# One-hots of the second route moved behind the top-k, and the norm of the query stage taken by token

## The chip, the cores and the metric

The kernel runs on one core of one Trainium2 chip. The metric is device time in microseconds (us); lower is better. The time before is 3706.23 us, the median of three runs (3695.01 to 3707.44). The profile comes from one more execution, which took 3707.92 us.

## The reference

Two layers of a diffusion backbone work on 256 latent tokens and 256 context tokens of width 1024. Each layer has a token mixer (attention, an SSD branch and an mLSTM branch, merged and projected) and then a PEER channel mixer with 16384 experts. The change touches the PEER part alone:

```
h2 = rmsnorm(x, norm2_g[l]) * (1.0 + sc2) + sh2
q = (xb @ w_q).reshape(PEER_BLOCK, PEER_HEADS, 2, PEER_QDIM // 2)
s = einsum('thpd,hpkd->thpk', q, subkeys)
s1, i1 = top_k(s[:, :, 0], 16);  s2, i2 = top_k(s[:, :, 1], 16)
cand, cidx = all sums s1 + s2, all indices i1 * 128 + i2
sc, pos = top_k(cand, 16);  idx = take_along_axis(cidx, pos)
g = softmax(sc)
act = gelu(einsum('thkd,td->thk', u[idx], xb))
out = einsum('thk,thkd->td', g * act, v[idx])
```

Layer 0 does it for the context tokens and for the latent tokens, layer 1 for the latent tokens only.

## The kernel before, in words

The kernel does not gather experts. It computes the activation of every expert for every token, multiplies it with a gate matrix that is zero for experts not chosen, and multiplies the result with all of v. u and v stream through in 128 chunks of 512 KB each; a chunk is split on chip into a high part (ScalarE, function `hi`) and a rest (VectorE, `lo`), each in two halves, and TensorE multiplies with both parts (`dots` for u, `sums` for v).

There are three passes: the context tokens of layer 0, the latent tokens of layer 0, the latent tokens of layer 1. A pass is: 16 query chunks (`w`, the weights of the query projection, each followed by a product with its keys, `key_scores`), then 128 `u` chunks, then 32 groups of gate products. The `v` chunks of the first pass run between the `u` chunks of the second, one each in turn; this second pass is called the double pass here, the first and the third the single passes. In a single pass a chunk is 16 matmuls, in the double pass a pair of chunks is 40.

SyncE issues all the DMAs in program order. Function `chunk` loads a chunk into one of four slots, so it waits until TensorE has finished the chunk four places earlier: four `u` chunks in a single pass, two pairs in the double pass.

While `u` chunks run, VectorE does the top-k in small steps, one step a chunk (`rank`): the first 128 tokens at chunks 3 to 49, the second 128 tokens at chunks 50 to 96. After each half the chosen indices are turned by TensorE (`route`, at chunks 56 and 104). From them VectorE makes 32 one-hot blocks a pass (`one_hot2`, 8 tokens each, bfloat16, 256 KB), for the second of the two sub-key indices. The list `MAKE_AT` says at which chunk each is made and `STORE_AT` at which chunk SyncE stores it to DRAM (`keep_hot2`). The blocks go into a ring of four: block g waits until block g - 4 has been stored. A store waits until its block is made and until the store before it has landed. Before, the first 16 blocks are made at every second chunk from 60 on, the other 16 at chunks 107 to 122, and each is stored five chunks later. The loaded-back blocks are needed in the gate products, after the last chunk.

At the start of the first and third pass there is no other work beside the norm. ScalarE squares the residual (`squares`), TensorE adds the squares over the features with a matrix of ones (`norm_sums`, eight fp32 products with 256 columns), VectorE makes mean plus epsilon (`variance`), ScalarE takes the root (`deviation`), VectorE the reciprocal over 128x256 elements (`inverse`). Then for each of eight feature blocks VectorE multiplies with the reciprocal root (`normal`), ScalarE applies scale and shift twice, once rounded into `h2hi` and once in full (`modulated`), and VectorE subtracts the two (`h2_low`). The first query chunk takes each block as it comes, then the second query chunk runs. For the double pass the same functions are called between the gate products of the pass before.

Of the kernel before, what the change touches and what calls it, by code (L numbers as in the profile page):

```python
# [17 lines left out]
F32 = mybir.dt.float32  # L18
# [7 lines left out]
P = 128  # L26
D = 1024
# [99 lines left out]
def write_program(nc, x_in, c_in, wmod_in, win_in, wsm_in, wbr_in, wout_in, wq_in, sub_in, u_in, v_in,  # L127
# [3 lines left out]
    with ExitStack() as ctx:  # L131
# [353 lines left out]

        RANK_AT, EXP_AT, ROUTE_AT = 3, (37, 86), (56, 104)
        HALF_GROUPS = GROUPS // 2
        MAKE_AT = [60 + 2 * g for g in range(HALF_GROUPS)] + [107 + g for g in range(HALF_GROUPS)]
        STORE_AT = [m + 5 for m in MAKE_AT]
        hot2_kept = {pp: nc.dram_tensor(f"hot2_kept{pp[0]}{pp[1]}", (GROUPS, P, GROUP * P), BF16, kind="Internal").ap()  # L490
                     for l_ in range(DEPTH) for pp in passes(l_)}

# [12 lines left out]
        def _(sp):  # L505
# [38 lines left out]
            for l in layers:  # L544
# [9 lines left out]
                for pp in passes(l):  # L554
                    ahead = 0
                    if before:
                        ahead = 4
                        for j in range(ahead):
                            chunk(("w", pp, j))
                        sp.wait_ge(*at("hot2", before, GROUPS - 1))  # L560
                        sp.wait_ge(*at("ssd_xd", "hot1", before, GROUPS - 1))
                    else:
                        for ahead in (2, 4):
                            sp.wait_ge(*at("mix", l, ahead - 1))
                            for j in (ahead - 2, ahead - 1):
                                chunk(("w", pp, j))
                        sp.wait_ge(*at("mix", l, KB - 1))
                    sp.dma_start(keys[:, :, :], sub_in[l]).then_inc(*inc("keys_in", pp, by=16))
                    for j in range(ahead, WQ):
                        chunk(("w", pp, j))  # L570
                    for c in range(CHUNKS):
                        if before:
                            chunk(("v", before, c))
                        chunk(("u", pp, c))
                        if c in STORE_AT:
                            keep_hot2(pp, STORE_AT.index(c))
                    for g in range(5):
# [24 lines left out]
        def _(pe):  # L602
# [21 lines left out]
            def mm(o, l_, r, first=True, last=True):  # L624
                return pe.matmul(o, l_, r, start=first, stop=last)  # L625
# [6 lines left out]
            def mm3(o, w, x, first, last):  # L632

                mm(o, w[0], x[0], first, False)
                mm(o, w[0], x[1], False, False)
                return mm(o, w[1], x[0], False, last)

            mod_bank = [None]

# [30 lines left out]
            for l in layers:  # L670
# [417 lines left out]
                def norm_sums(pp, b):  # L1088
# [3 lines left out]
                        i = mm(b[:, 0:SEQ], ones, h2T[:, k, :], k == 0, k == KB - 1)  # L1092
                    i.then_inc(*inc("ss2", pp))

                def dots(n, q, low_at, read_at, fresh=None):

                    pe.wait_ge(cnt.sem("u_read"), read_at)
# [224 lines left out]
        def _(act):  # L1322
            def fn(o, i_, f, **kw_):
                return act.activation(o, i_, f, **kw_)  # L1324
# [24 lines left out]
            for l in layers:  # L1349
# [339 lines left out]
                def deviation(pp):  # L1689

                    act.wait_ge(*at("ss2_read", pp))
                    fn(rstd2, rstd2, ACT.Sqrt).then_inc(*inc("std2", pp))

                def hi(key):

# [63 lines left out]
                for pp in passes(l):  # L1759
                    if before is None:  # L1760
                        squares(pp, 0, KB - 2, (l,))
                        for j in range(2):
                            hi(("w", pp, j))
                        squares(pp, KB - 2, KB, (l,))
                        deviation(pp)
# [98 lines left out]
        def _(dve):  # L1864
# [42 lines left out]
            for l in layers:  # L1907
# [468 lines left out]
                def variance(pp):  # L2376

                    b = bank("ss2", pp)
                    dve.tensor_scalar(rstd2, b[:, 0:SEQ], 1.0 / D, EPS, ALU.mult, ALU.add
                                      ).then_inc(*inc("ss2_read", pp))  # L2380
                    dve.wait_ge(*at("ss2_read", pp))

                def inverse(pp):

                    dve.wait_ge(*at("std2", pp))
                    link(dve.reciprocal(rstd2, rstd2))

                def normal(pp, k):

                    tok = slice(pp[1] * SEQ, (pp[1] + 1) * SEQ)  # L2390
                    tt(h2T[:, k, :], XT[:, k, tok], rstd2, ALU.mult).then_inc(*inc("xn2", pp, k))

                def h2_low(pp, k):

                    dve.wait_ge(*at("h2hi", pp, k))
# [151 lines left out]
                before = None  # L2547
                for pp in passes(l):
                    if before is None:
                        variance(pp)  # L2550
                        inverse(pp)
                        for k in range(KB + 2):
                            if k < KB:
                                normal(pp, k)
                            if k >= 2:
                                h2_low(pp, k - 2)
                    for j in range(WQ):
# [11 lines left out]
                    for c in range(CHUNKS):  # L2569
# [225 lines left out]
```

## Time and profile before

| what | before |
|---|---|
| time, median of three runs | 3706.23 us |
| time of the profiled execution | 3707.92 us |
| its span on the core | 3706.1 us |
| TensorE matmul busy | 3580.2 us, 97% |
| VectorE busy | 2688.2 us, 73% |
| ScalarE busy | 1948.8 us, 53% |
| DMA, mean over the span | 167 GB/s |

The span is the time from the first to the last instruction of the program; the rest of the profiled execution's time lies around it. A busy share is a mean over stages that have different limits, so the stages are read one by one: a window of the trace, with how many matmuls of a kind it holds, gives the time that a chunk takes there. In the trace, `high` and `low` are the two parts of a chunk, `hot_made` is the ring of one-hot blocks, `hot_kept` their place in DRAM, `h_pair` the normed activations in two parts, and L1878 is the helper of all two-operand VectorE operations. PE is TensorE, PEld its weight loads, DVE is VectorE, ACT is ScalarE, SPq is SyncE's queue.

### The profile page before, as it was taken

To read this page: it belongs to the slowest core of one execution; us is meant where nothing else is said; L and a number is where in the kernel's file an instruction comes from. 1 tells how busy PE (TensorE), PEld (TensorE's weight loads), DVE (VectorE), ACT (ScalarE), POOL (GpSimd) and SP (SyncE) were. 2 spreads that over 40 slices of the span, in tenths; PEclk is the share of its full clock that TensorE was granted. 3 is DMA by queue.
4 is the path that set the end of the run, shared out by engine and by line. 5 is a ranking of instruction groups with operands and counts; after the bars stand their busy time and mean duration, and the time that the engine had idled before them with its cause. 6 is when DMAs were issued, how large, how long until landed. Compare 5 with 4: busy or idle time off the path is not lost.

```text
span 3706.1 us, 61475 instructions
## 1 busy us (share of the span) xinstructions
PE 3580.2 (97%) x22710; PEld 3119.2 (84%) x22710; DVE 2688.2 (73%) x5607; ACT 1948.8 (53%) x3730; POOL 181.4 (5%) x134
## 2 busy tenths in 40 slices
PE   7999999999999999999999999999899999999999
PEld 5886787888888899999988888888698887888888
DVE  4548733599967688888767776775765899786666
ACT  3345522566666555555556544534454666674443
POOL 0002000000004000000003100000100000050000
PEclk9999999999999999999999999999999999999999
DMA  5223222466777566667677666633044566745665
GB/s 206 80 69 127 96 93 95 129 182 186 212 226 240 165 186 184 186 197 209 195 206 234 189 188 199 203 118 114 10 162 137 176 187 203 223 154 174 185 186 170
DMA packets 169962, 618.73 MB, mean 167 GB/s; under 512 B 18992, under 2 KB 20528, under 8 KB 158000
## 3 DMA queue, kind: packets, MB, share of 16 engines
q1 hardware_dynamic: 169776, 616.51, 53.3%
q8 instruction: 86, 1.41, 0.2%
q14 instruction: 100, 0.82, 0.1%
HBM read 590.22 MB, written 26.21 MB: 166 GB/s over the span
## 4 chain that ended last, share of the span: by engine, by line
PE 81%; DVE 14%; ACT 2%; issue 1%; DMA 1%; SPq 0%; DVEq 0%; ACTq 0%
PE ps L625 52%; PE ps L1122 13%; PE ps L1140 9%; PE ps L1124 6%; DVE low L1878 4%; DVE arena L1878 3%; ACT arena L1324 1%; DMA hot_kept<-hot_made 1%; DVE hot_made L1878 1%; DVE arena L2430 0%; DVE arena L2421 0%; DVE ring_low L1878 0%; DVE arena L2423 0%; DMA ring<-wmod_in 0%; PE ps L864 0%
## 5 line engine op out<-in xcount | busy, mean ns | idle before, releaser
L1324 ACT ACTIVATE high<-ring 128x512 fp32r<-128x512 f32 x1632 | 1026.8, 632 | 1034.6 <-PE ps L625 468.7
L625 PE MATMUL ps<-h_pair,high 128*128 128x512 f32 x3456 | 1241.6, 399 | 25.8 <-DVE low L1878 14.0
L1878 DVE TENSOR_TENSOR low<-ring,high 128x512 fp32r<-128x512 f32 x1632 | 1072.0, 690 | 229.0 <-ACT high L1324 219.2
L625 PE MATMUL ps<-h_pair,low 128*128 128x256 f32 x3456 | 978.8, 283 | 0.0
L625 PEld LDWEIGHTS ps<-h_pair,high 128*128 128x128 f32 x3456 | 653.4, 189 | 188.4 <-DVE low L1878 29.3
L1122 PE MATMUL ps<-wt,high 128*128 128x512 f32 x2016 | 710.3, 398 | 5.7 <-DVE low L1878 5.7
L625 PEld LDWEIGHTS ps<-h_pair,low 128*128 128x128 f32 x3456 | 654.6, 189 | 0.0
L1124 PE MATMUL ps<-wt,low 128*128 128x256 f32 x2016 | 564.5, 280 | 0.0
L1324 ACT ACTIVATE arena<-ps 128x256 f32<-128x256 f32 (+2 forms) x659 | 275.5, 428 | 388.1 <-PE ps L625 334.8
L1122 PEld LDWEIGHTS ps<-wt,high 128*128 128x128 f32 x2016 | 380.1, 189 | 98.5 <-issue 3.0
L1878 DVE TENSOR_TENSOR arena<-ps,arena 128x256 f32<-128x256 f32 (+3 forms) x606 | 337.8, 561 | 77.1 <-PE ps L625 67.8
L625 PE MATMUL ps<-arena 128*128 128x128 f32 (+7 forms) x2536 | 358.0, 314 | 27.2 <-ACT arena L1324 15.9
L1140 PE MATMUL ps<-wt,high 128*128 128x256 f32 x2048 | 375.5, 284 | 6.3 <-DVE low L1878 6.0
L1124 PEld LDWEIGHTS ps<-wt,low 128*128 128x128 f32 x2016 | 381.4, 189 | 0.0
L625 PEld LDWEIGHTS ps<-arena 128*128 128x128 f32 (+2 forms) x2536 | 290.6, 192 | 81.6 <-issue 53.1
L1140 PEld LDWEIGHTS ps<-wt,high 128*128 128x128 f32 x2048 | 318.8, 191 | 15.1 <-DVE low L1878 8.2
L1140 PE MATMUL ps<-wt,low 128*128 128x256 f32 x1024 | 289.8, 283 | 0.0
L2479 DVE TENSOR_SCALAR wt<-arena 128x256 fp32r<-128x256 f32 x384 | 111.9, 291 | 202.3 <-PE ps L1124 200.6
L2661 POOL TENSOR_TENSOR arena<-hot_found,ring 128x768 f32<-128x768 bf16 x96 | 143.7, 1499 | 2199.6 <-DMA hot_kept<-hot_made 2085.0
L625 PE MATMUL ps<-x_high,ring_low 128*128 128x512 f32 (+1 forms) x672 | 237.4, 353 | 0.0
L1324 ACT ACTIVATE arena<-arena 128x256 f32<-128x256 f32 (+3 forms) x520 | 209.5, 421 | 49.6 <-DVE arena L1878 23.6
L1140 PEld LDWEIGHTS ps<-wt,low 128*128 128x128 f32 x1024 | 196.0, 191 | 0.0
(204 smaller groups left out, 4279.0 us busy)
## 6 DMA issues: line engine op xcount, KB each, us to landing
ring<-u_in SPq DMA_DIRECT2D x384, 512.0 KB, 3.7
ring<-v_in SPq DMA_DIRECT2D x384, 512.0 KB, 3.6
ring<-win_in SPq DMA_DIRECT2D x54, 1024.0 KB, 4.9
ring<-wmod_in SPq DMA_DIRECT2D x24, 1024.0 KB, 5.0
ring<-wq_in SPq DMA_DIRECT2D x48, 512.0 KB, 3.7
hot_kept<-hot_made SPq DMA_DIRECT2D x96, 256.0 KB, 4.4
ring<-wmod_in SPq DMA_DIRECT2D x48, 512.0 KB, 5.0
hot_later<-hot_kept SPq DMA_DIRECT2D x90, 256.0 KB, 3.9
```

Of the source, the lines that this page charges most:

```text
L625: return pe.matmul(o, l_, r, start=first, stop=last)
L1122: pe.matmul(ps[j], w_hi[:, k, :], wt[:, v % 2, :, :].rearrange("p a b -> p (a b)"), start=first, stop=False, skip_group_check=True)
L1124: i = pe.matmul(ps[j][:, 0:SEQ], w_lo[:, k, :], wt[:, v % 2, 0, :], start=False, stop=False, skip_group_check=True)
L1140: i = pe.matmul(o, w[:, k, :], wt[:, v % 2, b, :], start=first and j % 2 == 0 and w is w_hi and b == 0, stop=False, skip_group_check=True)
L1324: return act.activation(o, i_, f, **kw_)
L1878: return dve.tensor_tensor(o, a, b, op)
L2479: link(dve.tensor_scalar(wt[:, v % 2, 0, :], A[:, c, :], 1.0, None, ALU.mult))
L2661: return pool.tensor_tensor(o, a, b, ALU.mult)
```

## The change

All 32 one-hot blocks are made after the second half's top-k: the first 16 two at a time at chunks 99 to 106, the other 16 as before at chunks 107 to 122. Each is stored three chunks later instead of five, so two are stored at each of the chunks 102 to 109 and one at each of 110 to 125. The waits of the stores and of the ring are the same.

At the start of the first and third pass the sums of squares are taken with the squares as the stationary operand and two columns of ones, which puts the tokens on partitions: 16 small products, and mean, root and reciprocal then work on 128x4 elements. TensorE spreads the result back over the partitions with two products into a bank (`norm_rows`). `normal` reads it there and applies the scale too, ScalarE adds the shift once while rounding, and `h2_low` adds the shift and subtracts in one operation. TensorE has products that nobody reads before and after `norm_rows` (`keep_busy`). The first two query chunks run interleaved, the second four blocks behind the first (`first_dots`). In the double pass, the norm keeps its layout but uses the new three operations a block.

```diff
-        MAKE_AT = [60 + 2 * g for g in range(HALF_GROUPS)] + [107 + g for g in range(HALF_GROUPS)]
-        STORE_AT = [m + 5 for m in MAKE_AT]
+        MAKE_AT = [99 + g // 2 for g in range(HALF_GROUPS)] + [107 + g for g in range(HALF_GROUPS)]
+        STORE_AT = [m + 3 for m in MAKE_AT]
...
-                        if c in STORE_AT:
-                            keep_hot2(pp, STORE_AT.index(c))
+                        for g in range(GROUPS):
+                            if STORE_AT[g] == c:
+                                keep_hot2(pp, g)
...
+            def keep_busy(products, b):
+                for _ in range(products):
+                    mm(b[:, 0:P], ident, ident)
...
+                def norm_sums_by_token(pp, b):
+                    for k in range(KB):
+                        pe.wait_ge(*at("sq2", pp, k))
+                        for t in range(2):
+                            i = pe.matmul(b[:, 2 * t:2 * t + 2], h2T[:, k, t * P:(t + 1) * P], ones[:, 0:2],
+                                          start=k == 0 and t == 0, stop=k == KB - 1 and t == 1, skip_group_check=True)
+                    i.then_inc(*inc("ss2", pp))
+                def norm_rows(pp):
+                    pe.wait_ge(*at("ss2_read", "inverse", pp))
+                    for t in range(2):
+                        i = mm(ps[7][:, t * P:(t + 1) * P], rstd2[:, 2 * t:2 * t + 1].broadcast_to([P, P]), ident)
+                    i.then_inc(*inc("ss2", "rows", pp))
+                def first_dots(pp):
+                    key = [("w", pp, j) for j in range(2)]
+                    for step in range(KB + 4):
+                        for j, kk in ((0, step), (1, step - 4)):
+                            if not 0 <= kk < KB:
+                                continue
...
+                            if j == 0:
+                                pe.wait_ge(*at("h2lo", pp, kk))
...
+                            mm(o, w_hi[:, kk % 4, :], h2_pair[:, kk, :, :].rearrange("p a b -> p (a b)"), kk == 0, False)
+                            i = mm(o[:, 0:SEQ], w_lo[:, kk % 4, :], h2hi[:, kk, :], False, kk == KB - 1)
+                            if j == 0 and kk % 4 == 3:
+                                i.then_inc(cnt.sem("half_free"), 1)
+                            if j == 1 and kk == KB - 1:
+                                i.then_inc(cnt.sem("half_free"), 2)
...
-                        norm_sums(pp, claim("ss2", pp))
+                        norm_sums_by_token(pp, claim("ss2", pp))
                         for b in range(8):
                             if holder[b]:
                                 pe.wait_ge(*at(*holder[b]))
                             holder[b] = None
                         turn[0] = 0
+                        keep_busy(3, ps[0])
+                        norm_rows(pp)
+                        keep_busy(6, ps[0])
                         if l == 0:
                             pe.sem_inc(cnt.sem("u_read"), 2)
+                        first_dots(pp)
+                        key_scores(pp, 0)
...
-                    for j in range(WQ):
+                    for j in range(0 if before else 2, WQ):
...
-                    for o in (h2hi, h2T):
-                        i = fn(o[:, k, :], h2T[:, k, :], ACT.Identity, scale=scale2[:, k, s_:s_ + 1],
-                               bias=mod[:, l, 24 + k, s_:s_ + 1])
-                    i.then_inc(*inc("h2hi", pp, k))
+                    fn(h2hi[:, k, :], h2T[:, k, :], ACT.Identity, bias=mod[:, l, 24 + k, s_:s_ + 1]
+                       ).then_inc(*inc("h2hi", pp, k))
...
-                    tt(h2T[:, k, :], XT[:, k, tok], rstd2, ALU.mult).then_inc(*inc("xn2", pp, k))
+                    dve.scalar_tensor_tensor(out=h2T[:, k, :], in0=XT[:, k, tok], scalar=scale2[:, k, s_:s_ + 1], in1=rows,
+                                             op0=ALU.mult, op1=ALU.mult).then_inc(*inc("xn2", pp, k))
...
-                    tt(h2lo[:, k, :], h2T[:, k, :], h2hi[:, k, :].bitcast(F32), ALU.subtract
-                       ).then_inc(*inc("h2lo", pp, k))
+                    dve.scalar_tensor_tensor(out=h2lo[:, k, :], in0=h2T[:, k, :], scalar=mod[:, l, 24 + k, s_:s_ + 1],
+                                             in1=h2hi[:, k, :].bitcast(F32), op0=ALU.add, op1=ALU.subtract
+                                             ).then_inc(*inc("h2lo", pp, k))
...
-                        variance(pp)
-                        inverse(pp)
+                        variance(pp, 4)
+                        inverse(pp, 4)
+                        dve.wait_ge(*at("ss2", "rows", pp))
                         for k in range(KB + 2):
                             if k < KB:
-                                normal(pp, k)
+                                normal(pp, k, ps[7][:, 0:SEQ])
...
-                        if c in MAKE_AT:
-                            one_hot2(pp, MAKE_AT.index(c))
+                        for g in range(GROUPS):
+                            if MAKE_AT[g] == c:
+                                one_hot2(pp, g)
```

## Rows read from the trace of the kernel before

**Rows 1.** The page: busy time, and the chain that ended last.

```profile
PE 3580.2 (97%) x22710; PEld 3119.2 (84%) x22710; DVE 2688.2 (73%) x5607; ACT 1948.8 (53%) x3730; POOL 181.4 (5%) x134
PE 81%; DVE 14%; ACT 2%; issue 1%; DMA 1%; SPq 0%; DVEq 0%; ACTq 0%
```

**Rows 2.** Windows, us: length, busy time (instructions) by engine, PE clock, DMA share, GB/s.

```profile
761.40:864.80 103.40, 102.19 (x577) 88.44 (x576) 100.77 (x244) 69.21 (x147) 0.00 (x0) 1.00 0.60 183
896.10:1007.50 111.40, 106.10 (x577) 88.01 (x577) 109.24 (x257) 70.56 (x147) 0.00 (x0) 1.00 0.72 207
1062.00:1090.00 28.00, 28.00 (x162) 24.54 (x161) 22.29 (x41) 17.68 (x41) 0.00 (x0) 1.00 0.85 272
1881.10:1955.30 74.20, 71.09 (x482) 63.76 (x481) 49.55 (x98) 37.28 (x72) 0.00 (x0) 1.00 0.76 217
1400.00:1500.00 100.00, 100.00 (x710) 94.10 (x709) 83.08 (x175) 57.84 (x110) 0.00 (x0) 1.00 0.62 186
```

**Rows 3.** SyncE in order of time, single pass: start us, us, issue.

```profile
1045.02 0.38 SPq L531 DMA_DIRECT2D hot_kept<-hot_made  x1
...
1049.56 0.33 SPq L531 DMA_DIRECT2D hot_kept<-hot_made  x1
...
1055.64 0.33 SPq L531 DMA_DIRECT2D hot_kept<-hot_made  x1
1056.01 0.43 SPq L524 DMA_DIRECT2D ring<-u_in  x1
```

**Rows 4.** Single pass, 1045 to 1095: SyncE's waits; landings of the stores; of the loads.

```profile
SPq L530 <- DMA hot_kept<-hot_made: 29.7, 15, 2.8
...
DMA to landing us min/median/max: 2.1/2.8/4.5
...
ring<-u_in SPq DMA_DIRECT2D x15, 512.0 KB, 4.5
```

**Rows 5.** The page's costliest groups: count | busy us, mean ns | idle, releaser.

```profile
L1324 ACT ACTIVATE high<-ring 128x512 fp32r<-128x512 f32 x1632 | 1026.8, 632 | 1034.6 <-PE ps L625 468.7
...
L1878 DVE TENSOR_TENSOR low<-ring,high 128x512 fp32r<-128x512 f32 x1632 | 1072.0, 690 | 229.0 <-ACT high L1324 219.2
```

**Rows 6.** Double pass in order of time: SyncE, then VectorE.

```profile
1890.68 0.33 SPq L524 DMA_DIRECT2D ring<-u_in  x1
...
1895.56 0.69 DVE L1878 TENSOR_TENSOR hot_made<-iota_twice,route 128x1024 bf16<-128x1024 bf16 x1 [1.94 <-DMA hot_kept<-hot_made]
```

**Rows 7.** Start of the first pass in order of time: TensorE, VectorE, TensorE.

```profile
657.96 3.62 PE L625 MATMUL ps<-arena,kept 128*128 128x256 f32 x16
666.60 0.77 PE L625 MATMUL ps<-h_pair,high 128*128 128x512 f32 x1 [5.03 <-DVE h_pair L1878]
...
661.69 0.42 DVE L2379 TENSOR_SCALAR ring<-ps 128x256 f32<-128x256 f32 x1 [2.65 <-PE ps L625]
662.66 1.75 DVE L2386 RECIPROCAL ring<-ring 128x256 f32<-128x256 f32 x1 [0.55 <-ACT ring L1324]
664.45 1.10 DVE L1878 TENSOR_TENSOR arena<-XT,ring 128x256 f32<-128x256 f32 x3
...
678.46 0.61 PE L625 MATMUL ps<-arena,ring 128*128 128x128 f32 x4
678.83 0.47 PE L625 MATMUL ps<-h_pair,high 128*128 128x512 f32 x1
```

**Rows 8.** Nearest forms elsewhere: a group by form; then two places in order of time.

```profile
L2273 DVE RECIPROCAL arena<-arena 128x4 f32<-128x4 f32 x12 | 2.1, 178 | 0.4
...
1978.29 3.21 DVE L2529 SCALAR_TENSOR_TENSOR XT<-ps,mod,XT 128x256 f32<-128x256 f32 x8
...
2063.57 0.51 PE L625 MATMUL ps<-vec,ring 128*128 128x2 f32 x4
```

**Rows 9.** A window over the first two query chunks, columns as in rows 2.

```profile
667.00:677.00 10.00, 9.93 (x25) 6.20 (x25) 6.04 (x14) 7.30 (x15) 0.00 (x0) 0.50 0.15 41
```

**Rows 10.** The chain of waits in the first pass's gate products.

```profile
1110.66 74.48 PE ps L625 x688
```

More of the change, by code:

```diff
@@ new lines, in norm_rows @@
+                def norm_rows(pp):
[9 more added lines that the diff above has]
+                                continue
+                            n, q, hf = PN[key[j]], QN[key[j]], kk // 4
+                            if kk == 0:
+                                pe.wait_ge(cnt.sem("u_read"), dot_free(q))
+                            if kk % 4 == 0:
+                                pe.wait_ge(cnt.sem("low_made"), 2 * HN[key[j]] + 1 + hf)
+                            if j == 0:
+                                pe.wait_ge(*at("h2lo", pp, kk))
+                            half = slice(hf * HALF, (hf + 1) * HALF)
+                            w_hi = high[:, n % 2, half].rearrange("p (k m) -> p k m", k=4)
+                            w_lo = low[:, n % 4, half].rearrange("p (k m) -> p k m", k=4)
+                            o = dot_bank(q)
+                            mm(o, w_hi[:, kk % 4, :], h2_pair[:, kk, :, :].rearrange("p a b -> p (a b)"), kk == 0, False)
[4 more added lines that the diff above has]
+                                i.then_inc(cnt.sem("half_free"), 2)
@@ L1683, in modulated, with deviation @@
                     act.wait_ge(*at("xn2", pp, k))
-                    for o in (h2hi, h2T):
-                        i = fn(o[:, k, :], h2T[:, k, :], ACT.Identity, scale=scale2[:, k, s_:s_ + 1],
-                               bias=mod[:, l, 24 + k, s_:s_ + 1])
-                    i.then_inc(*inc("h2hi", pp, k))
-                def deviation(pp):
+                    fn(h2hi[:, k, :], h2T[:, k, :], ACT.Identity, bias=mod[:, l, 24 + k, s_:s_ + 1]
+                       ).then_inc(*inc("h2hi", pp, k))
+                def deviation(pp, part=rstd2):
                     act.wait_ge(*at("ss2_read", pp))
-                    fn(rstd2, rstd2, ACT.Sqrt).then_inc(*inc("std2", pp))
+                    fn(part, part, ACT.Sqrt).then_inc(*inc("std2", pp))
                 def hi(key):
@@ L1764, in _ @@
                         squares(pp, KB - 2, KB, (l,))
-                        deviation(pp)
+                        deviation(pp, rstd2[:, 0:4])
                         for k in range(KB):
@@ L2374, in _, with variance, inverse, normal @@
                 dve.wait_ge(*at("mix_read", l, KB - 1))
-                def variance(pp):
+                def variance(pp, width=SEQ):
                     b = bank("ss2", pp)
-                    dve.tensor_scalar(rstd2, b[:, 0:SEQ], 1.0 / D, EPS, ALU.mult, ALU.add
+                    dve.tensor_scalar(rstd2[:, 0:width], b[:, 0:width], 1.0 / D, EPS, ALU.mult, ALU.add
                                       ).then_inc(*inc("ss2_read", pp))
                     dve.wait_ge(*at("ss2_read", pp))
-                def inverse(pp):
+                def inverse(pp, width=SEQ):
                     dve.wait_ge(*at("std2", pp))
-                    link(dve.reciprocal(rstd2, rstd2))
-                def normal(pp, k):
-                    tok = slice(pp[1] * SEQ, (pp[1] + 1) * SEQ)
-                    tt(h2T[:, k, :], XT[:, k, tok], rstd2, ALU.mult).then_inc(*inc("xn2", pp, k))
+                    dve.reciprocal(rstd2[:, 0:width], rstd2[:, 0:width]).then_inc(*inc("ss2_read", "inverse", pp))
+                    dve.wait_ge(*at("ss2_read", "inverse", pp))
+                def normal(pp, k, rows=rstd2):
+                    s_ = pp[1]
+                    tok = slice(s_ * SEQ, (s_ + 1) * SEQ)
+                    dve.scalar_tensor_tensor(out=h2T[:, k, :], in0=XT[:, k, tok], scalar=scale2[:, k, s_:s_ + 1], in1=rows,
+                                             op0=ALU.mult, op1=ALU.mult).then_inc(*inc("xn2", pp, k))
                 def h2_low(pp, k):
+                    s_ = pp[1]
                     dve.wait_ge(*at("h2hi", pp, k))
-                    tt(h2lo[:, k, :], h2T[:, k, :], h2hi[:, k, :].bitcast(F32), ALU.subtract
-                       ).then_inc(*inc("h2lo", pp, k))
+                    dve.scalar_tensor_tensor(out=h2lo[:, k, :], in0=h2T[:, k, :], scalar=mod[:, l, 24 + k, s_:s_ + 1],
+                                             in1=h2hi[:, k, :].bitcast(F32), op0=ALU.add, op1=ALU.subtract
+                                             ).then_inc(*inc("h2lo", pp, k))
                 def read_in(key):
```

## The prediction

> **What bounds the kernel now.** I read the page first: TensorE is busy 97% of the span, and 81% of the chain that ended last is its work, so a microsecond counts only where TensorE waits [rows 1]. Then I took windows by stage and looked for such waits. There are three kinds near the change.
>
> In a single pass, chunks 13 to 48 (top-k of the first 128 tokens, no one-hots) and chunks 60 to 95 (the same operations for the second 128 tokens, with 16 one-hots between them) each hold 36 chunks, as the 577 matmuls say (16 a chunk). The first takes 103.4 us, the second 111.4 us, with VectorE busy 109.2 of them: there VectorE is the limit [rows 2]. A chunk at full pace is 28.0 us over 162/16, so 2.8 us.
>
> In the double pass a clean pair takes 100 us over 710/40 = 5.65 us; while the second 16 blocks are made, 12 pairs take 74.2 us instead of 67.8 [rows 2]. The reason stands in [rows 6]: VectorE stands 1.94 us before a one-hot until a store has landed, because the ring of four needs the store of block g - 4, which SyncE issues only after the next pair's loads; the splits queued behind it on VectorE come late, and TensorE waits for them.
>
> At the start of the first and third pass the chain goes from engine to engine: sums done at 661.6, first query product at 666.60, third query chunk at 678.83 [rows 7], and TensorE runs at half clock for most of it [rows 9].
>
> **One-hots leave the top-k.** In each single pass the second window should fall to the pace of the first: 111.4 - 103.4 = 8.0 us less. The ends are 0 and 111.4 - 36 x 2.8 = 10.6; the twin window is the nearest row. Two passes: -16.0. In the double pass TensorE sets the pace there already: 0.
>
> **Stores, two a chunk.** This is what the change adds. SyncE does, for each of the chunks 102 to 109: load, store A, store B. A waits until the B before it has landed, B until A has landed, and the next load is queued behind both. SyncE already waits for a landing before 15 of 16 stores in a single pass [rows 4], one a chunk, and just keeps up: median landing 2.8 + 0.06 against 2.8 a chunk. Now it is two landings a chunk.
>
> The cycle from B to B in a single pass, by two readings. By landings: the load follows B by 0.37 us (1055.64 to 1056.01), a store queued after its load lands 4.9 us after that load's issue (1890.68 to 1895.56, [rows 6]; 1045.02 to 1049.56 in [rows 3] is 4.5 from the store's own issue), then 0.06: 5.3. By bytes: load and store A are 786 KB, at the 272 GB/s of the window where they overlap (third window) [rows 2] 2.9 us, and B alone in the queue the smallest landing, 2.1 [rows 4]: 5.0. I take 5.2. The first load behind the stores is issued 0.43 + 4.5 + 0.43 = 5.3 us after the one before it, 2.5 late. Seven more cycles lose 5.2 - 2.8 = 2.4 each: 16.8. The 16 single stores behind them lose 0.06 each, 1.0, and give nothing back. Against it stands the slack of a load: it is issued three chunks before its use, 8.4 us, and needs 4.5 to land, then 0.63 and 0.69 for the first half's split [rows 4, 5] and about 0.1 of hand-over, 5.9, so 2.5 is hidden. Sum 2.5 + 16.8 + 1.0 - 2.5 = 17.8 a pass. Bounds: two landings of 2.1 and the 0.06 twice make 4.3 and 11.5 us a pass, two of 4.5 make 9.1 and 45. What waits: loads wait on SyncE, ScalarE's split on the load, VectorE and TensorE behind. Two passes: +35.6.
>
> In the double pass the cycle holds two loads and two stores. By landings, 0.8 for the two issues, 4.9, 0.06: 5.8, which leaves out that the v load is ahead of the u load. By bytes 1.31 MB at 272 GB/s, 4.8, and B's 2.1: 6.9. I take 6.9, since the v load is there. First delay: the v load normally follows the u load by half a pair, 2.8, now by 4.9 + 0.5 = 5.4, 2.5 late; seven cycles at 1.25 make 8.8; 2.5 is hidden by the slack: +8.8. Bounds: 0 (cycle under 5.65) and, at 4.9 for each landing, 29. Behind it, the second 16 blocks lose their wait: stored three chunks on, block g - 4 is issued two pairs earlier than now. Gain 74.2 - 67.8 = 6.4, ends 0 and 6.4. In the first 16 the ring wait stays as it is (two blocks a chunk, so g - 4 is again stored one pair on), but in the shadow of the store cycle. Net +2.4.
>
> The Trainium skill, page "DMA: Bandwidth & Descriptors", section "Specifications", gives 358 GB/s of HBM bandwidth for one core. Here the most that a window shows is 272 GB/s at a DMA share of 0.85 [rows 2]. By the page's figure the cycles would be 2.2 + 2.1 = 4.3 and 3.7 + 2.1 = 5.8 us, an estimate; it would bring out the rival *short landings* below.
>
> **The norm at the start of passes one and three.** Sums: 32 records of a 128x2 product; four take 0.51 us of which about 0.17 is the depth of the pipe, so 0.11 each [rows 8]: 3.6 us against 3.62 now [rows 7]: 0. Mean, root and reciprocal: 0.42 to about 0.18, 0.42 to about 0.2 (estimates by the small reciprocal), 1.75 to 0.18 [rows 7, 8]: -2.0. Added: two 128x128 fp32 products, 0.61 with the pipe [rows 7], two hand-overs of 0.1, and 0.1 because the three filler products start only when the mean has been read: +0.9. From the first `normal` to the first product: now 2.15 (664.45 to 666.60); three scaled operations at 0.39, (3.21 - 0.47)/7 [rows 8], and one of 0.48: 1.75: -0.4. So the first product starts 1.5 earlier, at 665.1. Then VectorE gives a block every 0.8 us (two operations), the last at 670.7; now ScalarE, with two a block, gives one every 0.98. The second chunk runs four blocks behind, so after 671.4 four steps of 0.35 and the scores of 0.37 are left: the third chunk starts at 673.4 (0.2 for hand-overs) instead of 678.83: -5.4, if TensorE stays at 2.4 GHz. Before it ran at half clock, 1.2 GHz, from 667 to 677 [rows 9], after 5.03 us of idling [rows 7]; now the longest idle stretch is about 0.7. At 1.2 GHz the steps double and the gain is about 2. Ends: -7 (the first two chunks wholly hidden behind the norm) and 0. I take 5.4, twice: -10.8.
>
> In the double pass's norm ScalarE loses eight operations and VectorE gains some 0.04 each on 16; between the gate products TensorE runs 74 us without a gap [rows 10], which hides both: 0, at most 1 us if VectorE comes late.
>
> **Sum.** -16.0 + 35.6 + 2.4 - 10.8 = +11.2 on the profiled execution's 3707.9, so 3719.1. The median of the runs is 1.7 lower than that execution: 3717. A difference under 0.5%, 18.5 us, is about what a measurement of this kernel can't tell from no change.
>
> **Rivals.**
>
> *Slow landings* (slower). Place: SyncE between the stores of chunks 102 to 109. B is never alone and takes the median 2.8; A, its load issued some 1.7 us ahead, lies between 2.8 and 4.5, 3.6: cycle 6.5. A single pass then loses 1.0 + 7 x 3.7 = 26.9, the double pass at 7.6 loses 13.7: -16.0 - 6.4 - 10.8 + 53.8 + 13.7 = +34, 3740. It decides (over +18.5) from a cycle of 5.7 in the single passes. For it: no landing read there [rows 4] was of a store by itself. Against: 2.1 was seen.
>
> *Short landings*. Both stores take the smallest landing [rows 4], cycle 4.3 in a single pass, 5.8 in the double pass (the first reading): 11.5 and 1 lost, -33.2 + 23 + 1 = -9, 3697. For it: the queue is emptier than there if TensorE stalls. Against: the median is 2.8.
>
> *Stores hidden* (faster). SyncE runs so far ahead that the stores cost nothing: -16.0 - 6.4 - 10.8 = -33, 3673. Against it: the slack is 2.5 us, and eight chunks need more.
>
> *Clock stays down* in the norm: 2 instead of 5.4 each, 3724.
>
> **Chances.** Forecast 0.45, slow landings 0.27, short landings 0.12, stores hidden 0.08, clock down 0.08. The forecast's own range is 3706 to 3730, so a part of it, and of the clock's case, lies over 3724.7: slower 0.34, within 0.5% 0.56, faster 0.10. Range 3690 to 3746: it holds short and slow landings and leaves out hidden stores and cycles over 7.
>
> **What would show it.** Chunks 60 to 95 of a single pass in about 103.5 us; SyncE's stores in pairs, A to A about 5.2 us apart, at 16 stores of each single pass; chunks 102 to 127 some 18 us longer than now, with ScalarE waiting for u loads; the double pass without VectorE waiting for stores at blocks 20 to 31; third query chunk 15.5 us after the first sum instead of 20.9, TensorE's clock at 1.0 throughout. Wrong: if A to A is near 2.8 a store and TensorE has no gaps there, or if ScalarE or the query loads, not VectorE, pace the first two query chunks.

## The result, and the profile after

The changed kernel takes 3718.85 us (median of 21 runs, 3708.51 to 3730.48) against 3706.77 us (21 runs, 3692.70 to 3714.74): a ratio of 1.0042, 95% interval 1.0031 to 1.0053. It is slower by less than half a per cent, as forecast (3717). Three terms of the sum were off, and their errors partly cancel.

The page first, span, busy time and the chain that ended last (they answer to [rows 1]).

```profile
span 3719.6 us, 61615 instructions
...
PE 3578.9 (96%) x22786; PEld 3130.7 (84%) x22786; DVE 2687.6 (72%) x5607; ACT 1928.8 (52%) x3706; POOL 180.7 (5%) x134
...
PE 81%; DVE 12%; DMA 4%; ACT 2%; issue 1%; SPq 0%; DVEq 0%; ACTq 0%
```

TensorE's busy time is what it was; the span is 13.5 us longer. In the chain VectorE lost 2% of the span and DMA won 3: part of the path now waits for landings. Where, the stretches tell. Each is the time from the first matmul of one chunk to the first of another, in the two profiled executions: "60 to 95" ends with the first matmul of chunk 96 (36 chunks), "96 to 127" with the first of chunk 127 (31 chunks).

| stretch | before, us | after, us | difference | forecast |
|---|---|---|---|---|
| first sum to third query chunk, first pass | 20.87 | 17.73 | -3.1 | -5.4 |
| the same, third pass | 20.79 | 15.83 | -5.0 | -5.4 |
| query chunks 0 and 1, double pass | 7.55 | 6.05 | -1.5 | 0 |
| chunks 60 to 95, first and third pass | 111.5 | 103.3 | -8.2 each | -8.0 each |
| chunks 96 to 127, first pass | 87.4 | 103.5 | +16.1 | +17.8 |
| the same, third pass | 87.4 | 103.3 | +15.9 | +17.8 |
| chunks 96 to 127, double pass | 182.1 | 190.4 | +8.3 | +2.4 |
| all else | | | -0.8 | 0 |
| span | 3706.1 | 3719.6 | +13.5 | +11.2 |

Windows of the changed kernel, columns as in [rows 2]: chunks 60 to 95 and 96 to 127 of the first pass; chunks 110 to 127 and 96 to 127 of the double pass.

```profile
892.80:996.10 103.30, 102.13 (x578) 88.50 (x577) 100.65 (x243) 69.10 (x147) 0.00 (x0) 1.00 0.59 183
996.13:1099.66 103.53, 93.58 (x501) 78.94 (x500) 73.69 (x129) 54.01 (x126) 3.60 (x2) 0.97 0.72 234
...
1892.74:1988.96 96.22, 96.22 (x683) 90.49 (x681) 71.19 (x132) 51.68 (x101) 3.35 (x2) 1.00 0.75 224
1798.55:1988.96 190.41, 180.17 (x1246) 168.32 (x1244) 133.52 (x251) 95.43 (x188) 3.35 (x2) 0.98 0.71 213
```

The kernel before, chunks 96 to 127 of the first and of the double pass:

```profile
1007.56:1094.96 87.40, 87.40 (x501) 76.64 (x500) 64.06 (x115) 56.19 (x126) 2.10 (x2) 1.00 0.73 230
1795.87:1977.95 182.08, 178.97 (x1246) 165.23 (x1245) 122.01 (x234) 95.94 (x188) 2.42 (x2) 1.00 0.69 200
```

In the first line VectorE has lost its 16 one-hots (of 257 instructions in [rows 2], 243 are left; the ends of the windows take in two others) and TensorE sets the pace. In the second, 501 matmuls as before take 16 us longer: TensorE is idle for 10 of them and busy 6 us longer, in part at half clock (two stretches of 3.4 us, granted clock 0.97 over the window). The third pass has one such stretch and loses the same, so the clock does not set the loss. DMA runs no harder, 234 GB/s at a share of 0.72 against 230 at 0.73: by these means it isn't the bytes, which the second semaphore below tests.

SyncE in that stretch, in order of time (start us, us; x2 joins the two stores of a chunk, with the wait between them):

```profile
1001.94 3.14 SPq L524 DMA_DIRECT2D ring<-u_in  x2
1005.12 4.90 SPq L531 DMA_DIRECT2D hot_kept<-hot_made  x2
1010.07 0.43 SPq L524 DMA_DIRECT2D ring<-u_in  x1
1011.91 2.81 SPq L531 DMA_DIRECT2D hot_kept<-hot_made  x2
1014.76 0.42 SPq L524 DMA_DIRECT2D ring<-u_in  x1
1016.62 2.79 SPq L531 DMA_DIRECT2D hot_kept<-hot_made  x2
...
1041.48 3.01 SPq L531 DMA_DIRECT2D hot_kept<-hot_made  x2
1044.55 0.42 SPq L524 DMA_DIRECT2D ring<-u_in  x1
```

Seven cycles from first store to first store, 1005.12 to 1041.48, take 5.19 us each; 5.2 was forecast. But the first of them, at 6.79 us, holds the start of the row of stores. A load is issued only when the second store is, and from load to load, 1010.07 to 1044.55, a cycle is 4.93 us (5.04 in the third pass): against the 2.8 us of a chunk the loads fall 2.1 behind in each. The waits of SyncE and of ScalarE from 1000 to 1056 us:

```profile
SPq L530 <- DMA hot_kept<-hot_made: 36.7, 19, 4.1
```

```profile
ACT high L1376 <- DMA ring<-u_in: 26.6, 11, 3.9
```

The kernel before, the same window:

```profile
ACT high L1324 <- DMA ring<-u_in: 1.2, 3, 0.7
```

ScalarE's wait for loads has gone from 1.2 to 26.6 us. That is the forecast's chain: stores on SyncE, late loads, ScalarE's split.

The double pass has one wait more. VectorE's and TensorE's waits there, chunks 96 to 111:

```profile
DVE hot_made L1928 <- DMA hot_kept<-hot_made: 18.4, 12, 2.8
```

```profile
PE ps L1187 <- DVE low L1928: 10.2, 5, 3.1
```

VectorE stands 18.4 us, in 12 stops, before a one-hot until the store of block g - 4 has landed; the splits of the weights are queued behind, and TensorE waits 10.2 us for them. The wait that [rows 6] show for the second sixteen is gone (96.22 us for chunks 110 to 127, no idle TensorE); it has gone over to the first sixteen.

The start of the first pass on TensorE in order of time (it answers to [rows 7]), and the stretch from first sum to first query product as a window, first and third pass:

```profile
657.81 4.70 PE L1106 MATMUL ps<-kept,arena 128*128 128x2 f32 x32
662.99 1.62 PE L626 MATMUL ps<-kept 128*128 128x128 f32 x6 [0.48 <-issue]
664.40 1.06 PE L626 MATMUL ps<-kept,ring 128*128 128x128 f32 x4
665.26 2.32 PE L626 MATMUL ps<-kept 128*128 128x128 f32 x12
667.38 0.47 PE L626 MATMUL ps<-h_pair,high 128*128 128x512 f32 x1
```

```profile
657.81:667.38 9.57, 9.09 (x56) 9.03 (x54) 3.03 (x9) 3.20 (x6) 0.00 (x0) 0.64 0.33 111
2839.64:2847.61 7.97, 7.49 (x57) 7.43 (x55) 2.94 (x9) 3.23 (x7) 0.00 (x0) 0.82 0.40 132
```

The first product comes 9.57 us after the first sum, where [rows 7] have 8.64: later, not 1.5 earlier. The granted clock is 0.64: it falls to half 2.3 us after the first sum, and the sums take 4.70 us instead of the 3.6 forecast. In the third pass it falls 5.0 us after the first sum, when the sums (3.63 us) are done, and is 0.82.

The first two query chunks of the double pass, before and after:

```profile
1189.54:1197.09 7.55, 7.55 (x37) 6.60 (x37) 3.96 (x7) 2.34 (x5) 0.00 (x0) 0.78 0.24 68
1194.32:1200.37 6.05, 6.05 (x36) 5.36 (x37) 3.96 (x7) 2.33 (x5) 0.00 (x0) 1.00 0.28 88
```

The same work, busy throughout, at a granted clock of 0.78 and of 1.00: the 1.5 us are the clock.

### The profile page after: what moved, and what is told of

Same layout as the page of the kernel before. It is cut to its first block, busy times and chain, and to the rows that moved or that the text cites. A ratio compares the mean times of both kernels' runs of the same rounds, so it can differ in the third digit from the quotient of the medians.

```text
span 3719.6 us, 61615 instructions
## 1 busy us (share of the span) xinstructions
PE 3578.9 (96%) x22786; PEld 3130.7 (84%) x22786; DVE 2687.6 (72%) x5607; ACT 1928.8 (52%) x3706; POOL 180.7 (5%) x134
## 4 chain that ended last, share of the span: by engine, by line
PE 81%; DVE 12%; DMA 4%; ACT 2%; issue 1%; SPq 0%; DVEq 0%; ACTq 0%
PE ps L626 51%; PE ps L1169 13%; PE ps L1187 10%; PE ps L1171 6%; DVE low L1928 4%; DMA hot_kept<-hot_made 3%; DVE arena L1928 3%; ACT arena L1376 1%; DVE arena L2485 1%; DVE arena L2476 1%; DMA ring<-u_in 0%; DVE arena L2478 0%; DVE ring_low L1928 0%; DVE arena L2482 0%; DVE arena L2473 0%
## 5 line engine op out<-in xcount | busy, mean ns | idle before, releaser
L1376 ACT ACTIVATE arena<-arena 128x256 f32<-128x256 f32 (+3 forms) x520 | 209.3, 421 | 41.6 <-DVE arena L2001 18.4
```

## The experiments

Ratios are to the kernel before on the same chip, with 95% intervals. The theory: SyncE waits for each landing before the next store, in program order ahead of the loads, so two stores a chunk make the cycle about 5 us; in the double pass the ring's wait on VectorE adds to it; the norm gains little in the first pass because the clock falls during its sums.

**The norm alone**: the changed kernel with the old lists.

```diff
-        MAKE_AT = [99 + g // 2 for g in range(HALF_GROUPS)] + [107 + g for g in range(HALF_GROUPS)]
-        STORE_AT = [m + 3 for m in MAKE_AT]
+        MAKE_AT = [60 + 2 * g for g in range(HALF_GROUPS)] + [107 + g for g in range(HALF_GROUPS)]
+        STORE_AT = [m + 5 for m in MAKE_AT]
```

> The changed kernel with the one-hots made and stored where the kernel before has them (made at chunks 60 + 2g and 107 + g, stored five chunks on); the norm stays changed. Theory: the norm alone is worth what its stretches show in the profile of the changed kernel, third query chunk 17.73 instead of 20.87 us after the first sum in the first pass and 15.84 instead of 20.86 in the third, and the first query chunk of the double pass 1.5 us shorter: -3.1 - 5.0 - 1.5 = -9.6, so 3697, ratio 0.9974; chunks 60 to 95 of a single pass back at 111.4 us. Rival, my forecast's terms: -5.4 twice, 3696. Rival: the start of the passes gives the time back later (ScalarE and VectorE are no earlier with the u loads): ratio 1.000.

Measured: 3694.54 us against 3704.19, ratio 0.9979 (0.9965 to 0.9993). Chunks 60 to 95 are back at 111.4 us. The norm is a gain of its own. The 1.5 us of the double pass's first query chunks are not part of it: there they take 7.59 us at a granted clock of 0.78, as before. Without them the expectation is -8.1; measured is -7.8 by the ratio (3704.19 x 0.0021) and -9.7 by the medians, and the interval holds -2.6 to -13, so it can't tell -8.1 from -9.6.

**The one-hots alone**: the kernel before with the new lists and loops.

> The kernel before with only the one-hots moved (two a chunk at 99 to 106, then 107 + g, stored three chunks on); the norm stays as before. Theory, by the profile of the changed kernel: each single pass -8.1 in chunks 60 to 95 and +16.0 in chunks 96 to 127, the double pass +15.0 at chunks 101 to 106 and -6.6 - 0.6 for the second sixteen: +23.5, so 3730, ratio 1.0063. Rival, my forecast's terms: -16.0 + 35.6 + 2.4 = +22, 3729. Rival: the two parts are not independent (the later start of the passes shifts loads against stores): over 1.008 or under 1.004.

Measured: 3731.81 us, ratio 1.0076 (1.0059 to 1.0093); chunks 96 to 127 take 103.3, 187.8 and 104.5 us in the three passes, chunks 60 to 95 of a single pass 103.3, and the double pass's first two query chunks 6.05. So the parts of the change are a loss and a gain: 1.0076 x 0.9979 = 1.0055, and with the two intervals combined (0.0017 and 0.0014, so 0.0022) that holds the 1.0042 of both together.

**One store a chunk.**

```diff
-        MAKE_AT = [99 + g // 2 for g in range(HALF_GROUPS)] + [107 + g for g in range(HALF_GROUPS)]
+        MAKE_AT = [91 + g for g in range(HALF_GROUPS)] + [107 + g for g in range(HALF_GROUPS)]
```

> The changed kernel with the first sixteen one-hots made one a chunk at 91 + g instead of two a chunk at 99 + g/2, stored three chunks on as all others; so 32 chunks in a row, 94 to 125, store one block each. Theory (what costs is that the second store of a chunk waits for the landing of the first, and the next load stands behind both): with one landing of 2.8 us a chunk SyncE just keeps up, so the loss at chunks 102 to 111 goes, in the single passes but for 1 to 2 us of the small lags, and in the double pass wholly, whose gain from the second sixteen stays; three to five one-hots fall into the last chunks of the top-k, 0.5 each. 3707 - 9.6 (norm) - 2 x 8.1 + 2 x 2 (one-hots in the top-k) + 2 x 1.5 - 7.2 = 3681, ratio 0.993. Rival (the queue's bytes, not the waits: a load and a store are 786 KB, at 272 GB/s 2.89 us against 2.81 a chunk, with the slack of a load used up by the earlier sixteen): 0.1 more each chunk and a dense row of 32, 3 us a pass: 3686. Rival (any sixteen stores ahead of chunk 112 cost what they did in the changed kernel): 16 a single pass, 3713.

Measured: 3674.21 us, ratio 0.9930 (0.9913 to 0.9947). Windows: chunks 60 to 95 and 96 to 127 of the first pass, 96 to 127 of the double pass.

```profile
892.35:997.53 105.18, 103.07 (x579) 88.38 (x577) 102.52 (x246) 69.66 (x148) 0.00 (x0) 1.00 0.59 190
997.53:1085.43 87.90, 87.85 (x499) 76.71 (x500) 71.47 (x127) 55.46 (x126) 3.81 (x2) 1.00 0.82 263
1784.15:1960.26 176.11, 176.06 (x1246) 165.35 (x1244) 129.56 (x247) 95.31 (x189) 3.81 (x2) 1.00 0.77 227
```

The same 32 stores, and of the 16 us 0.5 are left (0.2 in the third pass). What cost was not the stores but two in a chunk. The end of the top-k gives back 1.9 us a pass.

**Two stores in flight.** Odd and even stores count on two semaphores, so a store waits for the last but one.

```diff
+        STORED = "stored", "vec_in"
...
-                if g:
-                    sp.wait_ge(*at("stored", "hot2", pp, g - 1))
+                if g >= 2:
+                    sp.wait_ge(*at(STORED[g % 2], "hot2", pp, g - 2))
...
```

The store itself and the other waits for stores use the same two.

> The changed kernel, but odd and even stores count on two semaphores, so that a store waits only for the landing of the last but one; times, places and the ring of four as in the changed kernel. Theory (the serial landings set the cycle): the next store no longer waits for the one just issued, and what is left is the bytes: a load and two stores are 1.05 MB, at 272 GB/s 3.9 us a chunk instead of the 5 us seen; a single pass loses 8 x (3.9 - 2.8) - 2.5 = 6 instead of 16, the double pass (1.57 MB a pair, 5.8 against 5.66) 1 instead of 15: 3719 - 20 - 14 = 3685, ratio 0.994. Rival (the ring of four, not the landing: a block of the first sixteen waits on VectorE for a store issued a chunk after it): A to A stays near 5 us and 7.5 us a pair, ratio 1.003 to 1.005. Rival (the bytes alone set the 5 us): the same, 1.004.

Measured: 3685.81 us, ratio 0.9952 (0.9935 to 0.9969). Two windows, chunks 96 to 127 of the first and of the double pass, then SyncE in order of time:

```profile
986.58:1076.62 90.04, 88.40 (x501) 76.56 (x500) 73.65 (x129) 55.22 (x126) 3.73 (x2) 1.00 0.86 270
1773.84:1956.91 183.07, 177.73 (x1246) 165.33 (x1244) 132.20 (x251) 95.43 (x188) 3.72 (x2) 1.00 0.75 221
```

```profile
1003.39 1.50 SPq L532 DMA_DIRECT2D hot_kept<-hot_made  x2
1004.93 0.43 SPq L525 DMA_DIRECT2D ring<-u_in  x1
1006.57 1.10 SPq L532 DMA_DIRECT2D hot_kept<-hot_made  x2
1007.73 0.46 SPq L525 DMA_DIRECT2D ring<-u_in  x1
```

Pairs take 0.9 to 1.5 us to issue instead of 2.8 to 4.9, the same bytes move at 270 GB/s instead of 234, and a single pass loses 2.6 instead of 16 us. That shows the serial landing as the cause there. The double pass kept half of its loss: 183.1 against the 175.8 it takes undisturbed (below), where the expectation had 1 us. The Trainium skill, page "DMA: Bandwidth & Descriptors", section "Why a DMA increments its semaphore by 16 and not by 1", says that with two DMAs in flight on one semaphore a wait can pass before the first has landed, and asks for one semaphore per slot in flight. No run here had two stores on one semaphore; what the second one is worth, this run shows.

**A ring of eight**, stores one after the other as in the changed kernel. The memory of the second half's scores is free behind the top-k.

```diff
-        hot2_made = nc.alloc_sbuf_tensor_at("hot2_made", [P, 4, GROUP * P], BF16, offset=arena_at + 4 * (e + 4096))
+        hot2_made = nc.alloc_sbuf_tensor_at("hot2_made", [P, 8, GROUP * P], BF16, offset=arena_at + 4 * (e + 4096))
...
-                    if g >= 4:
-                        dve.wait_ge(*at("stored", "hot2", pp, g - 4))
+                    if g >= 8:
+                        dve.wait_ge(*at("stored", "hot2", pp, g - 8))
...
```

> The changed kernel with a ring of eight blocks instead of four for the one-hots in SBUF (possible since all are made behind the top-k), so that VectorE makes block g when block g - 8, not g - 4, has been stored; stores still one after the other. In the changed kernel's double pass VectorE waits 18.4 us in 12 stops for stores in front of a one-hot at chunks 100 to 106, with the splits of the weights queued behind. Theory (that wait is what made the double pass lose 15.0 us where the store cycle alone was forecast to lose 8.8): VectorE's waits for stores go, chunks 101 to 106 lose 6 to 9 instead of 15, the single passes, where SyncE is four chunks ahead and not two pairs, stay at +16: 3719 - 7 = 3712. Rival (SyncE's landings alone set the pace, VectorE's wait lies in their shadow): chunks 101 to 106 still lose 13 to 15, 3719. Rival (the ring also sets the single passes): chunks 96 to 127 under 98 us instead of 103.4, 3700.

Measured: 3710.70 us, ratio 1.0007 (0.9994 to 1.0020). VectorE has no wait for stores left in the double pass. Window, chunks 96 to 127 of it:

```profile
1787.28:1968.92 181.64, 177.65 (x1245) 165.31 (x1244) 133.03 (x251) 94.19 (x188) 3.82 (x2) 1.00 0.72 223
```

It loses 5.8 us instead of 14.6; the single passes still lose 17. So in the double pass the ring's wait was over half of the loss, and the store cycle by itself costs 5.8, where the forecast had 8.8: from second store to second store a cycle is 6.5 us here, 7.7 in the changed kernel, and 6.9 in the forecast.

**Both.** Ring of eight and two semaphores.

> Both at once: the ring of eight and the two semaphores, all else as in the changed kernel. With two semaphores alone the double pass still lost 7.5 us at chunks 101 to 107 and VectorE waited 14.7 us for stores there; the single passes lost 2.6 and 3.7 of the 16. Theory (the rest in the double pass is the ring's wait): chunks 101 to 107 lose 0 to 2, single passes 2 to 4, time 3684 less 6 = 3679, ratio 0.993. Rival (the rest is the bytes of two loads and two stores, 1.57 MB a pair): still 6 to 8, 3685.

Measured: 3674.32 us, ratio 0.9910 (0.9888 to 0.9933). Chunks 96 to 127 of the first and the double pass:

```profile
990.81:1080.92 90.11, 88.25 (x501) 76.59 (x500) 73.51 (x129) 55.28 (x126) 3.73 (x2) 1.00 0.86 269
1779.63:1955.42 175.79, 175.79 (x1246) 165.34 (x1244) 131.78 (x251) 94.61 (x188) 3.73 (x2) 1.00 0.76 231
```

In the double pass TensorE has no idle time: 175.79 is its undisturbed pace, and the rival, the bytes, falls.

**Sums of 128 columns.**

```diff
-                            i = pe.matmul(b[:, 2 * t:2 * t + 2], h2T[:, k, t * P:(t + 1) * P], ones[:, 0:2],
+                            i = pe.matmul(b[:, t * P:(t + 1) * P], h2T[:, k, t * P:(t + 1) * P], ones[:, 0:P],
...
```

VectorE then reads two of each 128 columns.

> The changed kernel with the sums of the norm made by products 128 columns wide instead of 2 (all columns alike; two of each 128 are read). In the first pass the granted clock was 0.53 over the narrow sums, which took 4.70 us, and 0.50 behind them; in the third pass the same sums took 3.63. Theory (TensorE's clock fell because its products there were only two columns wide, and the half clock made sums, fillers and rows late): sums about 3.6, granted clock 1.0 from the first sum to the first query product in both passes, first query product 7.7 to 8.0 instead of 9.57 us after the first sum and third query chunk 15.6 instead of 17.73; about 3717. Rival (the clock falls there for another reason): clock 0.5 from 660 on, third query chunk 17.7.

Measured: 3716.97 us, one run. Windows from first sum to first query product, first and third pass, and the first pass on TensorE:

```profile
656.90:664.40 7.50, 6.47 (x55) 6.08 (x55) 3.00 (x9) 3.17 (x6) 0.00 (x0) 1.00 0.42 142
2828.30:2835.80 7.50, 6.45 (x57) 6.13 (x55) 2.63 (x8) 3.20 (x6) 0.00 (x0) 1.00 0.41 140
```

```profile
656.95 3.73 PE L1106 MATMUL ps<-kept,arena 128*128 128x128 f32 x32
661.16 0.91 PE L626 MATMUL ps<-kept 128*128 128x128 f32 x6 [0.48 <-issue]
661.90 0.61 PE L626 MATMUL ps<-kept,ring 128*128 128x128 f32 x4
```

Full clock in both passes; first product at 7.48, third query chunk at 15.63 us after the first sum. The gain, 2.1 us in the first pass and 0.2 in the third, is too small for the run's time. Nor does the first pass always lose it: in the profile of the ring of eight, with narrow sums, the clock there falls 5.2 us after the first sum, and the third query chunk comes at 15.63 us too.

**No fillers ahead of the rows.**

```diff
-                        keep_busy(3, ps[0])
```

> The changed kernel without the three filler products between the sums and the rows of the norm (their result is used nowhere); the six behind the rows stay. Theory (the fillers start when the mean has been read, and at half clock they take 1.62 us where the reciprocal is ready 0.3 after their start, so the rows wait for them): rows start 0.8 to 1.1 us earlier in the first pass and 0.3 in the third; third query chunk at 16.8 instead of 17.73 us after the first sum, if the clock is not lower for it. Rival (the fillers keep the clock, as they may be there to do): third pass loses what the first gains, its clock at 0.5 from the rows on.

Measured: 3723.66 us, one run. Third query chunk at 16.92 and 15.58 us; the clock from first sum to first product is 0.63 and 0.82, as in the changed kernel. At half clock the fillers held the rows up, and where the sums are narrow they do not keep the clock. Whether they are of use with wide sums wasn't tried.

**All of it**: both semaphores, ring of eight, wide sums, and only four chunks with two stores.

```diff
-        MAKE_AT = [99 + g // 2 for g in range(HALF_GROUPS)] + [107 + g for g in range(HALF_GROUPS)]
+        MAKE_AT = [95 + g - max(0, g - 7) // 2 for g in range(HALF_GROUPS)] + [107 + g for g in range(HALF_GROUPS)]
...
```

> A version that joins what the runs point to: the changed kernel with two semaphores for the stores, the ring of eight, the 128-column sums, and the first sixteen one-hots spread over twelve chunks (one each at 95 to 102, two each at 103 to 106) instead of eight. Theory: the double pass loses nothing at 101 to 111 (as with ring of eight and two semaphores), a single pass's chunks 96 to 127 take 88 to 89 us instead of 90.2 (half as many chunks with two stores; 87.4 is what they took before the change) with chunks 60 to 95 at 103.3, the first pass's third query chunk comes 15.6 us after the first sum at clock 1.0 instead of 17.7: 3674 - 2 x 1.5 - 2 = 3669, ratio 0.9897 against 0.991. Rival (a store in the chunk behind every load is lost time however it is waited for): 90 us in chunks 96 to 127, 3672. Rival (the first one-hots collide with the end of the top-k): chunks 60 to 95 at 104 to 105, 3671.

Measured: 3669.90 us against 3702.57, ratio 0.9907 (0.9891 to 0.9923). First pass, chunks 60 to 95 and 96 to 127; double pass, 96 to 127:

```profile
891.37:994.73 103.36, 102.19 (x579) 88.53 (x578) 100.70 (x243) 69.10 (x147) 0.00 (x0) 1.00 0.60 183
994.73:1083.17 88.44, 87.89 (x501) 76.59 (x500) 73.12 (x131) 54.53 (x126) 3.72 (x2) 1.00 0.88 274
1781.91:1957.69 175.78, 175.78 (x1245) 165.34 (x1244) 130.94 (x250) 93.95 (x188) 3.72 (x2) 1.00 0.79 230
```

It beats the kernel before by 0.9%, and so the changed one too. Stage by stage it is where the expectation put it; its interval overlaps those of one store a chunk and of ring and semaphores, so which of the three is fastest isn't measured.

## Why the prediction came out right, and where it didn't

- *One-hots leave the top-k*: -8.0 forecast, -8.2 measured. The twin window was the right row.
- *Stores, two a chunk, single pass*: +17.8 forecast, +16.1 and +15.9 measured, by the way that was forecast. The first load behind the stores comes 5.3 us after the one before it (1004.75 to 1010.07), as forecast. The cycle was sized a little too long: 4.93 us from load to load against 5.2, nearer the reading by bytes (5.0) than the one by landings (5.3); over seven cycles that is 1.9 us. The 5.19 from first store to first store match the forecast's 5.2 only because the longer first cycle is in them. The single stores behind the pairs gave nothing back, as forecast: TensorE is 14.4 us late at chunk 112 and 16.1 at 127 (third pass 15.1 and 15.9). The cause is shown: with two stores in flight 2.6 to 3.7 are left, with one a chunk 0.5 or less. Of the rivals, slow landings needed a cycle of 6.5 and short landings one of 4.3; 4.9 to 5.0 was measured.
- *Stores in the double pass*: this step failed. The forecast let the ring wait of the first sixteen lie "in the shadow of the store cycle", which put the cost at +8.8. The stores cost 14.6 over the undisturbed 175.8. VectorE's wait adds to the store cycle: the splits of the next weights stand behind the one-hots, and TensorE waits for them. With the ring of eight the store cycle alone cost 5.8, and with that and the second semaphore nothing. How the two waits feed each other (a late split frees a slot late for SyncE's next load) is argued, not tested; it agrees that over these cycles SyncE waits 13.9 us for TensorE to free a slot in the changed kernel (1824 to 1884 us) and 5.3 with the ring of eight (1813 to 1864). The gain behind it was right: 182.1 - 175.8 = 6.3 against 6.4.
- *Norm*: in the third pass -5.0 against -5.4, and from first product to third query chunk 8.2 and 7.9 us against the forecast's 8.3; TensorE's waits there are for VectorE's blocks, as forecast. (A slip in its sum: 3 x 0.39 + 0.48 is 1.65, not 1.75; 0.1 us.) In the first pass -3.1: the step that failed is the clock. The forecast argued from idle stretches, the longest of which would be 0.7 us, and expected 1.0 throughout; the clock fell during the sums, in which TensorE counts as busy. Sums, fillers and rows at half clock cost 2.1 us by the run with wide sums. The third pass was spared only because its clock fell behind the sums; it was not at 1.0 either.
- *Norm of the double pass*: no gain from the norm, as forecast. The 1.5 us there are the clock: the two profiles with the one-hots at their old places begin these chunks at half clock (0.78 over them, 7.55 and 7.59 us), the other nine at full clock (6.05), behind the same 2.3 us of idle TensorE. Why the move should keep the clock up stays open.
- The sum came out within 2.3 us because errors of opposite sign met: 3.6 less lost in the single passes, 5.9 more in the double pass, 2.7 less gained in the norm, and 1.5 (the clock in the double pass), 0.8 (all else) and 0.4 (the top-k) gained that weren't forecast. That closeness is luck.

## What to carry to other kernels

A store that waits for the one before it, on the engine that also issues the loads, costs a landing each time: count landings per load period, not bytes, and spread the stores to one a period or give them a second semaphore. Where a ring sits between two engines that both have other work queued behind its wait, its wait adds to the store's; price it, or test it with a deeper ring. A change that looks like no change can be a loss and a gain: here the norm is -0.2% and the one-hots, moved as they were, +0.8%. Moved one a chunk, or with two semaphores and the ring of eight, they are a gain by the difference of two runs (0.9930 and 0.9910 with the norm, 0.9979 for the norm alone).

## What the hardware showed that was not expected

TensorE's clock can fall while the engine counts as busy. Window from 660 to 667 us in the changed kernel:

```profile
660.00:667.00 7.00, 6.52 (x32) 6.46 (x33) 1.77 (x6) 1.76 (x5) 0.00 (x0) 0.51 0.30 125
```

Busy 6.52 of 7.00 us with 128x2 products and what follows, the granted clock is 0.51, the lower of the two levels, 1.2 GHz, for nearly all of it. From first sum to first product the profiles with narrow sums have 0.63 to 0.85 in all fourteen windows (seven kernels), those with sums of 128 columns 1.00 in all four (two kernels), with TensorE counted busy for less of it (6.47 of 7.50 us against 9.09 of 9.57). In six first passes the clock fell 2.3 to 2.7 us after the first narrow sum, in the other eight windows 4.8 to 5.4 us after, when the sums were done.

A stage that nothing touches has two paces. The `v` products that follow the double pass and those that follow the third pass run, in each execution, at one of two rates; two equal windows of the kernel before, then of the changed one:

```profile
2200.00:2300.00 100.00, 100.00 (x578) 87.44 (x578) 69.47 (x145) 45.70 (x73) 0.00 (x0) 1.00 0.62 189
3400.00:3500.00 100.00, 100.00 (x567) 86.66 (x566) 68.03 (x143) 44.93 (x71) 0.00 (x0) 1.00 0.61 185
```

```profile
2200.00:2300.00 100.00, 100.00 (x567) 86.70 (x567) 68.84 (x146) 44.67 (x72) 0.00 (x0) 1.00 0.62 186
3400.00:3500.00 100.00, 100.00 (x579) 88.15 (x578) 69.43 (x145) 45.71 (x73) 0.00 (x0) 1.00 0.63 189
```

578 matmuls in 100 us or 567, always busy at full clock. Over the 128 chunks of a stretch that is some 6 us (16 times eight chunks, at 22.2 or 22.6 us), and the two stretches change places between these two executions, so it cancels in the table. What sets the pace is not shown. With the first stage, whose sums began between 648.7 and 658.5 us in the profiles, it may be much of why runs of one kernel spread over 22 us; the runs without a profile do not show it. A change of 5 us is read from its stage or from many runs, not from one time.
